# Own-token projections as two token-major banks, 320 key slots, and another order of the weight units in a one-layer encoder step

### Which function is being tuned?

```python
z = rms_norm(x) @ w_in           # a, b | q, k, v | qi, ki, wi | ga, gb
u = a * sigmoid(b)               # 1024 wide; causal depthwise conv of width 31 over u
c = silu(layer_norm(conv(u))) @ w_conv_out
score = sum_h wi * relu(qi_h . ki)      # 16 indexer heads of 64
sel = top_k(score, 64 for the prompt, 80 for the sample)
o = softmax(q . k[sel]) @ v[sel]        # 16 heads of 128
x = x + (sigmoid(ga) * c + sigmoid(gb) * (o @ w_attn_out)) @ w_out
x = x + (silu(h @ w_gate) * (h @ w_up)) @ w_down     # h = rms_norm(x), inner width 5632
y = rms_norm(x)
```

### Which lines change?

It rewrites most functions. What the prediction speaks of:

1. Light units are token-major: one k tile of 128 rows by all 2048 columns, accumulated in two banks A or B whose partition halves hold different columns. No folding. `ga`, `gb`, `co`, `ao` and `out` are used as they stand; `q` and `qi` are transposed once (8 and 4 full transposes), and so are the merged m, h and each inner chunk (now 1024 wide, 5 and a half of them).
2. SK = 320: a core is prompt or sample, so the 192 slots of earlier chunks and 192 of the cached keys share a place. The cached keys are loaded there (zeros on prompt cores) and the computed ones added onto them (zeros on the sample cores, whose empty token slots are now zeros too). So the copy of computed keys, now on DVE, waits for the cached ones.
3. `kT` has three buffers; `pv` is 6 matmuls and one transpose (`o_T`).
4. The unit list: light and heavy units alternate throughout, `conv` units included; the start is 4 `qi` units, then `ki`. `co`, `ao`, `o` stay at units 105 to 144.
5. The input is transposed 128 tokens at a time, the own tokens' half ahead of the first unit.

```diff
+    units = part("qi", 0, 8, 0, 4) + part("ki", 0, 1)
+    units += spread(k(0, 1) + v(0) + k(2), part("qi", 0, 8, 4) + part("q", 0, 16))
+    heavy, light = k(3) + v(1) + k(4), part("ga", 0, 16)
+    conv = part("cb", 0, 4) + part("ca", 0, 4) + part("cb", 1, 4) + part("ca", 1, 4)
+    for n in range(8):
+        units += [conv[2 * n], light[2 * n], heavy[n], conv[2 * n + 1], light[2 * n + 1]]
+    units += spread(k(5) + v(2) + k(6, 7) + v(3), part("gb", 0, 16))
+    units += part("co", 0, 8) + part("ao", 0, 16) + part("o", 0, 16)
...
-    SK = PAST + KEYS
+    ALONE = 64
+    SK = ALONE + KEYS
...
+        s = max(end["k", p] + 2, end["q", 0] + 3, BIAS_AT + 1, scores_at[-1] + 4 if p else 0)
+        w = max(s + 4, end["v", p // 2] + 2, pv_at[-1] + 3 if p else 0)
+        follow(s, "scores", p)
+        if p + 3 < PAIRS:
+            follow(s, "load_keys", p + 3)
+        follow(s + 2, "probs_T", p)
+        follow(w, "pv", p)
+    for p in range(3):
+        follow(0, "load_keys", p)
...
             def load_keys(p):
-                if p < 2:
-                    sp.wait_ge(h_lo_ready, KD)
+                if p < 3:
+                    sp.wait_ge(h_lo_ready, 8)
                 else:
-                    sp.wait_ge(scores_done, p - 1)
-                sp.dma_start(kT[:, p % 2, :, 0:PAST], a["cache_kT"][p]).then_inc(ck_full[p % 2], 16)
+                    sp.wait_ge(scores_done, p - 2)
+                sp.dma_start(kT[:, p % 3, :, 0:PAST], a["cache_kT"][p]).then_inc(ck_full[p % 3], 16)
...
-            def fold_rows(x):
-                for j in range(KU):
-                    done = mm(folded_sum[:, j, :], proj[:, i % 2, j * P:(j + 1) * P], fold[:, 0:T], start=True, stop=True)
...
+                    for j in range(2):
+                        for h in range(2):
+                            done = mm(out[j][halves[h], :], own, raw[:, quarter(2 * j + h)],
+                                      start=start and name != "down", stop=stop and name != "down")
...
+            def k_(head):
+                p, h = head // 2, head % 2
+                dve.wait_ge(units_used, at["k", p, h] + 1)
+                dve.wait_ge(ck_full[p % 3], 16 * (p // 3 + 1))
+                if p >= 3:
+                    dve.wait_ge(scores_done, p - 2)
+                    dve.wait_ge(k_stored[p % 3], 16 * (p // 3))
+                v.tensor_copy(kT[:, p % 3, h, OWN:SK], H[h][:, KEYS - T:KEYS]).then_inc(k_copied, 1)
+                old = kT[:, p % 3, h, ALONE:OWN]
+                v.tensor_tensor(old, H[h][:, 0:KEYS - T], old, ALU.add).then_inc(k_copied, 1)
...
-        slots = [xp[s * T:(s + 1) * T] if prompt and s >= 0 else mine for s in range(c - before, c)]
+        slots = [xp[s * T:(s + 1) * T] if prompt and s >= 0 else np.zeros_like(mine) for s in range(c - before, c)]
```

More of the change, by code:

```diff
@@ L22 @@
 RING_RAW, RING_HI = 9, 3
-SPLIT = ("ki", "k", "v", "conv_a", "conv_b")
 AHEAD = 3
-KU, NU = 4, 512
-UNIT = KU * NU
+NU = 512
+UNIT = 4 * NU
 CLOSED = -1.0e38
[L30 to L78, removed]
@@ new lines, with make_plan, part, spread @@
+SPLIT = ("ki", "k", "v", "cb", "ca")
+FF_CHUNKS = 5
+XT_AFTER = 0
+def make_plan():
+    def part(name, i, cnt, first=0, last=None):
+        return [(name, i, u, cnt) for u in range(first, cnt if last is None else last)]
+    def spread(heavy, light):
+        out, done = [], 0
+        for n, x in enumerate(heavy):
+            out.append(x)
+            upto = (n + 1) * len(light) // len(heavy)
+            out += light[done:upto]
+            done = upto
+        return out
+    def k(*of):
+        return [x for i in of for x in part("k", i, 2)]
+    def v(i):
+        return part("v", i, 4)
+    units = part("qi", 0, 8, 0, 4) + part("ki", 0, 1)
[6 more added lines that the diff above has]
+    units += part("co", 0, 8) + part("ao", 0, 16) + part("o", 0, 16)
+    for j in range(FF_CHUNKS + 1):
+        cnt = 8 if j < FF_CHUNKS else 4
+        units += part("gate", j, cnt) + part("up", j, cnt)
@@ L114, in build, with follow @@
-    N = len(chunk_of)
-    sums = [(name, i) for name, i, _ in plan if name in ("qi", "q", "ga", "gb", "co", "ao")]
-    sum_no = {x: n for n, x in enumerate(sums)}
     after = [[] for _ in range(N)]
-    def follow(unit, step, arg):
+    def follow(unit, step, arg=0):
         after[unit].append((step, arg))
[L124 to L129, removed]
-            follow(e, name, i)
[L131 to L135, removed]
-            follow(e, "up", i)
-            follow(e + 1, "act", i)
@@ L166, in build @@
[L166 to L176, removed]
+        follow(SCORE_AT + 1 + r // 2, "top", r)
@@ new lines, in build @@
+    for p in range(3):
+        follow(0, "load_keys", p)
+    follow(0, "load_values", 0)
+    follow(end["ca", 1], "store_tail")
+    LN_AT = at["co", 0, 0] - 11
+    follow(LN_AT, "ln_mean")
+    follow(LN_AT + 2, "ln_var")
+    follow(LN_AT + 4, "ln_norm")
+    LAST_H = max(n for n, x in enumerate(units) if x[0] in ("q", "k", "v", "ga", "gb", "ca"))
+    follow(LAST_H, "load_late")
+    follow(N - 3, "y", 0)
+    follow(N - 1, "y", 1)
+    for n in range(N):
+        order = {"scores": 1, "probs_T": 1, "pv": 1, "o_T": 1}
+        after[n].sort(key=lambda x: order.get(x[0], 0))
@@ L189, in build @@
     for n in range(N):
[L190 to L198, removed]
```

1183 lines of the change are left out of this document (634 added, 549 removed).

### What did one profiled run look like?

How to read it: one execution, slowest core, us unless ns; L and a number is a source line. 1 busy time by engine, 2 the same in 40 slices (tenths; PEclk the granted TensorE clock), 3 DMA queues, 4 the chain that set the end, 5 groups by cost and what they waited for, 6 DMA issues and landing times.

```text
span 966.5 us, 9357 instructions; the slowest of 8 cores (955.0 to 966.5 us)
## 1 busy us (share of the span) xinstructions
PE 786.3 (81%) x3927; PEld 406.5 (42%) x3927; DVE 211.0 (22%) x285; ACT 182.3 (19%) x230; POOL 112.5 (12%) x132
## 2 busy tenths in 40 slices
PE   2999999999999999999877667776676766676674
PEld 2865566776677677665322121221221221221221
DVE  2623489623323223310002100000000000000001
ACT  3423355423223215212001200000000000000011
POOL 0000003999940000000000000000000000000000
PEclk9999999998999999999989999999999999999999
DMA  8999899988669877889999999999999999999995
GB/s 232 306 342 335 274 305 329 295 286 295 237 252 323 280 269 245 296 291 297 313 346 345 344 340 332 348 343 334 342 344 341 335 342 337 334 344 339 346 333 186
DMA packets 47302, 300.98 MB, mean 311 GB/s; under 512 B 7743, under 2 KB 10175, under 8 KB 11485
## 3 DMA queue, kind: packets, MB, share of 16 engines
q1 hardware_dynamic: 46109, 299.66, 91.9%
q10 hardware_dynamic: 1152, 0.73, 0.4%
HBM read 298.66 MB, written 1.71 MB: 311 GB/s over the span
## 4 chain that ended last, share of the span: by engine, by line
DMA 49%; PE 44%; DVE 5%; ACT 1%; issue 1%; ACTq 0%; SPq 0%; DVEq 0%
DMA w_raw<-in_w_down 16%; DMA w_raw<-in_w_up 14%; PE M L634 13%; DMA w_raw<-in_w_gate 8%; DMA w_raw<-in_w_o 6%; PE M L600 4%; PE M L588 4%; PE M L602 3%; PE M L601 3%; PE M L590 3%; PE M L589 3%; DVE w_lo L964 3%; DMA w_raw<-in_w_down_last 2%; DMA w_raw<-in_w_ao 2%; PE X L726 2%; PE TS L644 2%
## 5 line engine op out<-in xcount | busy, mean ns | idle before, releaser
L964 DVE TENSOR_TENSOR w_lo<-w_raw,w_hi 128x2048 fp32r<-128x2048 f32 (+1 forms) x49 | 115.4, 2361 | 73.4 <-ACT w_hi L774 73.1
L634 PE MATMUL PT<-w_raw,h_own 128*64 128x512 f32 x352 | 88.1, 626 | 47.0 <-DMA w_raw<-in_w_up 47.0
L634 PE MATMUL S<-w_raw,h_own 128*64 128x512 f32 x352 | 86.8, 615 | 48.1 <-DMA w_raw<-in_w_gate 48.1
L634 PE MATMUL M<-w_raw,h_own 128*64 128x512 f32 x448 | 110.6, 621 | 0.0
L774 ACT ACTIVATE w_hi<-w_raw 128x2048 fp32r<-128x2048 f32 (+1 forms) x49 | 92.5, 1895 | 33.5 <-PE M L602 30.3
L608 PE MATMUL M<-w_raw,act 128*64 128x512 f32 x320 | 77.3, 605 | 26.0 <-DMA w_raw<-in_w_down 26.0
L600 PE MATMUL M<-w_hi,h_hi 128*128 128x512 f32 x192 | 80.2, 418 | 5.0 <-DVE w_lo L964 3.1
L503 POOL TENSOR_TENSOR tap<-u_all,conv_w_sb 128x256 f32<-128x256 f32 x62 | 60.5, 976 | 164.8 <-DVE u_all L1108 159.9
L1199 DVE TENSOR_SCALAR proj<-PT,rstd 128x512 f32<-128x512 f32 x11 | 8.3, 751 | 319.3 <-PE PT L634 319.3
L602 PE MATMUL M<-w_hi,h_lo 128*128 128x512 f32 x192 | 77.2, 402 | 0.0
L601 PE MATMUL M<-w_lo,h_hi 128*128 128x512 f32 x192 | 77.0, 401 | 0.0
(11 more groups left out here) (175 smaller groups left out, 622.4 us busy)
## 6 DMA issues: line engine op xcount, KB each, us to landing
w_raw<-in_w_gate SPq DMA_DIRECT2D x44, 1024.0 KB, 25.7
w_raw<-in_w_up SPq DMA_DIRECT2D x44, 1024.0 KB, 25.9
w_raw<-in_w_down SPq DMA_DIRECT2D x40, 1024.0 KB, 25.9
w_raw<-in_w_k SPq DMA_DIRECT2D x16, 1024.0 KB, 7.1
w_raw<-in_w_q SPq DMA_DIRECT2D x16, 1024.0 KB, 7.5
w_raw<-in_w_v SPq DMA_DIRECT2D x16, 1024.0 KB, 7.5
w_raw<-in_w_ga SPq DMA_DIRECT2D x16, 1024.0 KB, 7.6
w_raw<-in_w_gb SPq DMA_DIRECT2D x16, 1024.0 KB, 7.6
```

Of the source, the lines that this page charges most:

```text
L634: done = mm(out[halves[kk % 2], :], own[:, u * KU + kk, :], raw[:, quarter(kk)], start=start and kk < 2, stop=stop and kk >= 2)
L964: v.tensor_tensor(w_lo[:, n % RING_RAW, 0:w], w_raw[:, n % RING_RAW, 0:w], w_hi[:, split_no[n] % RING_HI, 0:w].bitcast(f32), ALU.subtract) ...
```

### How long did it take before?

| what | value |
|---|---|
| median of 3 runs (lowest, highest) | 960.7 us (960.54, 963.32) |
| the profiled execution: its own time, its span on the slowest core (core 0) | 968.34 us, 966.5 us |
| PE, PEld, DVE, ACT, POOL busy | 786.3, 406.5, 211.0, 182.3, 112.5 us |
| HBM read, written | 298.66 MB, 1.71 MB |

### What was predicted before the run?

The second stage was taken as DMA-bound and unchanged at 531 us; conv_out starting 7.6 us sooner plus 3 us of better clock took the slowest span from 966.5 to 956 and the median to 950 us, range 930 to 957.

### What happened to the run time?

Faster: a run takes 0.71% less time than it did.

The changed kernel takes 956.25 us (median of 6 runs, 954.04 to 1000.41) against 962.01 us for the kernel before in the same six rounds (959.88 to 965.94). The ratio is 0.9929, with an interval of 0.99 to 0.9959: faster by 0.7%. The forecast was 950 us, 1.1% under 960.7, with 930 to 957 as the range; the result lies inside it by 0.75 us, and just above the 944 to 956 of the likeliest case. The highest run is one in which four cores ran at a clock of about 0.82; the ratios leave such runs out.

What follows compares the result with a forecast made beforehand.

Steps and rivals of the forecast that it cites:

- likeliest case: Both waits for cached keys occur as forecast: 944 to 956 us, chance 0.45.
- The bound: PE-heavy stage up to the first conv_out matmul (the border), then DMA bytes over rate, 531 us on core 0, unchanged.
- second stage: From the first conv_out matmul to the end: weight transfers at 335 GB/s and DMA share 0.99, 531 us on core 0.
- The start wait: Before unit 8, the second k unit: DVE's key copy waits for the first kT, PE stands some 6 us.
- The pair-3 wait: Ahead of unit 40: DVE waits for the cached keys of pair 3, PE stands 10.2 us, bounds 8 and 28.
- The cold clock: Behind the two long waits PE's clock falls to 0.50, costing 4 us, bounds 0 and 8.
- The work taken out: Before conv_out on core 0: folding 10.9, fewer slots 6.5, pv 6.6, waits of heavy units 4.5; together 28.5 us.
- The wait before conv_out: Last sigmoid and merge ahead of conv_out add a wait, between 0 and 2.3 us, taken as 2.0.
- The clock of die 0: Zeros in empty slots and the waits give cores 0 to 3 a better clock: 3 us off, between 0 and 4.8.
- From the span to the median: Slowest core's span goes from 966.5 to 956 us; the median, 8 us under the profiled execution, to 950.
- the key waits don't bite: Rival: the start gives 6.5 us, pair 3 10.2, the clock 4: 930 us; waits partly or not at all, chance 0.25.
- The slower case: Rival: key loads take 25.7 us like a weight unit instead of 7.9; 964 to 968 us, chance 0.07.

Runs made afterwards that it cites:

- third group: Four kernels on one chip against the kernel before: the change 0.9912, v(1) ahead of k(3) 0.9821, also v(0) first 0.9765, v(0) first with conv in a row 0.9763.
- second chip: Another chip, where the kernel before was profiled unedited and the changed kernel, also unedited, had a ratio of 0.9963 to it.

### Why was the prediction right, and where it was not?

**The bound.** Right. The second stage lasted 528.0 us on core 0 and 531.8 on core 6 against the 531 forecast, and moves of the border came through whole in the third group. But 531 was the stage of core 0 only: on core 6 it took 961.7 - 424.2 = 537.5 us before. I had the tail as unchanged. From the last weight's matmuls to the end core 0 took 11.0 us before and takes 949.2 - 939.9 = 9.3 now, since the output is worked off on 128 partitions instead of 64. That is 1.7 us which no term of the sum had. On cores 4 to 7 the whole stage is 3.7 us shorter on the mean (533.8 to 530.1); the other 2.0 are not accounted for.

**The start wait.** The place and the cause are right, and the end of it to 0.3 us. The second k unit was to start at 57.2 us and did at 57.48, the keys were to land at 51 and did by 51.7. The length was not: TensorE stood 8.6 + 1.6 = 10.2 us instead of some 6, as it had done the work ahead of the wait sooner, and the longer part was put down to the indexer keys and not to the low part. It stands later than the third k unit of a core at full clock before: 54.1 us on core 6. The row of 7.9 us for the landing would have been wrong for it: issued at 29.4, it took 22 us. What held was the count of bytes ahead, with some luck: 14.1 MB at 208 GB/s in the first 20 us were forecast, and 15.0 MB (290 GB/s x 51.7 us) had gone, with 266 GB/s in the first 20.

**The pair-3 wait.** Right: 10.2 us forecast, 9.26 + 0.70 measured, with the place, DVE's wait for the cached keys and the step on SP as said; the profile puts the 9.26 down to ACT, which had waited for DVE. The landing took 8.9 us instead of 7.9. The run with v(0) first showed that this, too, is bytes in the queue: there it took 12.2.

**The cold clock.** Right: 0.50 behind both waits, and the conv unit behind the second had its matmuls 0.43 us apart (180.97, 181.39, 181.82) instead of 0.23, 12 x 0.2 = 2.4 us for 2. The Trainium skill ("TensorE: Matmul & The Clock Gate", HAM oscillation) puts half clock down to gaps of TensorE, and the trace agrees with 0.50 after gaps of 8.6 and 9.3 us.

**The work taken out.** Right in sum, but for its base. The base is the step that failed: "the way from there to conv_out is 435.6 - 57.8 = 377.8 us". Those are 377.8 us of core 0 in one execution with its clock at 0.95 behind 200 us; core 6 in the same execution needed 424.2 - 54.1 = 370.1, and core 0 on the second chip 370.0 (53.2 to 423.2). The start of the third k unit on these two:

```profile
54.13 0.39 PE L588 MATMUL M<-h_hi,w_hi 128*128 128x256 f32 x1
```

```profile
53.16 0.38 PE L588 MATMUL M<-h_hi,w_hi 128*128 128x256 f32 x1
```

With 370 in its place my own terms give 57.2 + 6.0 + 370.0 - 1.9 - 28.5 + 1.2 + 10.2 + 2.0 + 4.0 = 420.2 us, and the border was at 421.2 and 420.4. That the sum comes so close is partly luck, since single terms miss by 2 us either way. `pv` costs 1.0 us a pair with its transpose instead of 0.83, and seven pairs stand ahead of the border instead of six: it gives 6 x 1.93 - 7 x 1.0 = 4.6 us, not 6.6. Of the 4.5 us of waits taken as gone, 1.0 of the kind (`issue`) is left and two of 0.8 before the scores are new. The wait before conv_out is 0.6 and not 2.0. And a conv unit takes 2.9 us, as its own pitch is 0.23 and not 0.12.

**The clock of die 0.** Wrong as a cause and as a size. I took "3 us off for a better clock on cores 0 to 3", for the zeros in the empty slots, between 0 and 4.8. On core 0 the border came 14.4 us sooner, 3.8 of it (as on core 6) by the work, so some 10.6 by the clock; and nothing shows that to be a gain of the change. The kernel before has a clock of 1.00 on all eight cores on another chip, copies on the prompt cores leave the change at 1.00, and zeros in the kernel before bring nothing (1.001). The peak-current rule of the Trainium skill ("TensorE: Matmul & The Clock Gate", Part 1) has a whole die fall to 13/16 once three cores of it run dense matmuls, and all-zero operands escape it. The trace of the kernel before on the second chip does not agree, with all eight cores at work and at 1.00 from 200 to 420 us. In the kernel before with zeros the level agrees, with 0.81 on cores 0 and 1 from 40 to 160 us, and the whole die does not, with 1.00 on cores 2 and 3 at the same time. What sets off those falls stays open.

**From the span to the median.** This is where a gain of 5.8 us became a forecast of 10.7. I took a difference worked out against a disturbed execution (968.3 us) off the median (960.7). Two errors met here: the slowest core's span came to 952.2 us, 4 under the forecast 956, and the median to 956.25, 6 over the forecast 950. On core 6 the change gives 3.8 us at the border and 1.7 in the tail, 5.5 us, and the medians show 962.01 - 956.25 = 5.8. That they agree to 0.3 us says little: the mean gain at the border was 3.6 us on cores 4 to 7 here and 1.7 us on the second chip (423.9 to 422.2). The warning stood in the rows, with core 4 at 423.6 us and core 6 at a clock of 0.994, and the sum should have been made on such a core. So the range held because it was wide enough for this error, not because the term of the clock was right.

**The rivals.** That the key waits don't bite was to give 930 us; taking them out by the order of units gave 939.3 against 953.5, 14 us instead of 20. With 2 us of cold clock each, the sum had 12.2 us for pair 3 and 8.5 for the start, and they gave 9.2 and 5.1; with the waits gone others came in, 3.0 us for the low part and 1.5 for the high part on core 0. The slower case, keys that take as long as a unit in the full stage, came true for the first keys (22 us) and was already in the byte count. For pair 3 it did not: the queue was as full but only a few transfers deep.

### What carries over to other kernels?

Work out a sum on a core, and a stretch, whose granted clock is undisturbed, and take the difference from there to the median; one profiled execution can carry 8 us of a clock that the median doesn't have. A small load behind a full queue lands by the bytes ahead of it. Put its first reader later, which is what gave 9 us here; putting the load ahead of weights that are wanted later should do as well, but was not run. It matters, as an engine that waits for it in order holds everything behind it. Where two waits stand in a row on a stream that the DMAs feed, taking out the first alone may only lengthen the second.

### What did the runs show that was not expected?

After a wait of 9 us on TensorE with a ring of nine units, the DMAs of the core fell from 347 GB/s (174 to 178 us) to 20 and 4 (178 to 186 us), 8 us behind the start of the wait at 169.5: the first 8 us of the wait cost no transfer time, and what came behind them did. And the low clock came in pairs of cores (0 and 1 at 0.957 and 0.961 beside 0.992 and 0.983 on the same die), in some executions and not in others of one program on one chip.
